# Norms' sums of squares: four groups of 32 output rows in place of four rows

## The diff under test

The four pieces of a half go to output rows 0 to 31, 32 to 63, 64 to 95 and 96 to 127, each from the same 128x32 stationary operand of ones. The root and the reciprocal are taken on 128 rows in place of 4, and the table that spreads them has 128 rows, of which each 32nd holds ones. For the heads, pieces t and t + 4 share a group of 32 rows, so that two rounds of four matmuls accumulate; root, reciprocal and spread table go from 16 rows to 128. Tables and tiles in SBUF change shape with it (`norm_tables`, and the same in two other places, cut below).

```diff
+GROUP = 32
 class RowNorm:
-        self.rows = rows or [ph.sb(f"{name}_rows{h}", [DT // 2, P]) for h in range(2)]
+        self.rows = rows or [ph.sb(f"{name}_rows{h}", [P, P]) for h in range(2)]
...
             for t in range(DT // 2):
-                last = self.nc.tensor.matmul(self.total[h][0:DT // 2, 0:P], self.pick[:, t, 0:DT // 2], self.sq[n % self.SQUARES][:, t * P:(t + 1) * P],
-                                             start=(k == 0 and t == 0), stop=(k + each == DT and t == DT // 2 - 1))
+                last = self.nc.tensor.matmul(self.total[h][GROUP * t:GROUP * (t + 1), 0:P], self.pick[:], self.sq[n % self.SQUARES][:, t * P:(t + 1) * P],
+                                             start=(k == 0), stop=(k + each == DT))
             last.then_inc(self.summed, 1)
...
-            self.nc.scalar.activation(self.rows[h][:], self.total[h][0:DT // 2, 0:P], ACT.Sqrt, scale=1.0 / (DT * P), bias=self.eps).then_inc(self.rooted[h], 1)
+            self.nc.scalar.activation(self.rows[h][:], self.total[h][:, 0:P], ACT.Sqrt, scale=1.0 / (DT * P), bias=self.eps).then_inc(self.rooted[h], 1)
...
-                last = self.nc.tensor.matmul(self.scale[h][:, t * P:(t + 1) * P], self.spread[0:DT // 2, t, :], self.rows[h][:], start=True, stop=True)
+                last = self.nc.tensor.matmul(self.scale[h][:, t * P:(t + 1) * P], self.spread[:, t, :], self.rows[h][:], start=True, stop=True)
...
 def norm_tables(nc, ph, consts, inside=None):
-        pick, spread = ph.sb("pick", [P, DT, DT]), ph.sb("spread", [DT, DT, P])
+        pick, spread = ph.sb("pick", [P, GROUP]), ph.sb("spread", [P, DT // 2, P])
...
 class HeadNorms:
-    ROWS = 2 * DT
+    COLS = 4
...
-        self.rows = tile("rows", [self.ROWS, P], 1, 0)
-        self.pick = tile("pick", [P, 2, DT, self.ROWS], 1, 4 * P)
-        self.spread = tile("spread", [self.ROWS, DT, P], 0, 4 * S)
+        self.rows = tile("rows", [P, P], 1, 0)
+        self.pick = tile("pick", [P, 2, 2, GROUP], 1, 4 * P)
+        self.spread = tile("spread", [P, DT, P], 0, 4 * S)
...
             for t in range(DT):
-                last = self.nc.tensor.matmul(self.bank[0:self.ROWS, 0:P], self.pick[:, kind, t, :], self.sq[:, t * P:(t + 1) * P],
-                                             start=(t == 0), stop=(t == DT - 1))
+                rows, again = slice(GROUP * (t % self.COLS), GROUP * (t % self.COLS + 1)), t // self.COLS
+                last = self.nc.tensor.matmul(self.bank[rows, 0:P], self.pick[:, kind, again, :], self.sq[:, t * P:(t + 1) * P],
+                                             start=(again == 0), stop=(again == 1))
...
-            self.nc.scalar.activation(self.rows[:], self.bank[0:self.ROWS, 0:P], ACT.Sqrt, bias=1e-6).then_inc(self.rooted, 1)
+            self.nc.scalar.activation(self.rows[:], self.bank[:, 0:P], ACT.Sqrt, bias=1e-6).then_inc(self.rooted, 1)
...
 def arrays_of(a, layers=(1, 2, 3)):
-    out["pick_rows"], out["spread_rows"] = np.tile(eye.reshape(1, DT * DT), (P, 1)), np.repeat(eye, P, axis=1)
+    spread_rows = np.zeros((P, DT // 2, P), np.float32)
+    for t in range(DT // 2):
+        spread_rows[GROUP * t, t, :] = 1.0
+    out["pick_rows"], out["spread_rows"] = np.ones((P, GROUP), np.float32), spread_rows.reshape(P, DT // 2 * P)
...
+    for t in range(DT):
+        row = GROUP * (t % 4) + 2 * (t // 4)
+        spread_heads[row, t, 0:64] = 1.0
+        spread_heads[row + 1, t, 64:] = 1.0
```

More of the change, by code:

```diff
@@ L905, in norm_tables @@
     if inside is None:
-        pick, spread = ph.sb("pick", [P, DT, DT]), ph.sb("spread", [DT, DT, P])
+        pick, spread = ph.sb("pick", [P, GROUP]), ph.sb("spread", [P, DT // 2, P])
     else:
-        pick, spread = inside("pick", [P, DT, DT], 4 * S + HALF), inside("spread", [DT, DT, P], 5 * S)
+        pick, spread = inside("pick", [P, GROUP], 4 * S + HALF), inside("spread", [P, DT // 2, P], 5 * S)
     landed = ph.sem("tables_landed")
@@ L912, in loads @@
         yield -41.0
-        sp.dma_start(pick[:].rearrange("p a b -> p (a b)"), consts["pick_rows"]).then_inc(landed, 16)
+        sp.dma_start(pick[:], consts["pick_rows"]).then_inc(landed, 16)
         sp.dma_start(spread[:].rearrange("p a b -> p (a b)"), consts["spread_rows"]).then_inc(landed, 16)
@@ L1503, in fast_lead @@
     norm = RowNorm(nc, ph, "lead", consts, tables, tuple([bank[i] for i in pair] for pair in banks), x, x, g, None, 1e-5, centre_at, scale_at, step,
-                   sums=(block_sum, None), sq=sq, halves=halves, rows=[inside(f"rows{h}", [DT // 2, P], 4 * S + HALF + (h + 1) * P) for h in range(2)])
+                   sums=(block_sum, None), sq=sq, halves=halves, rows=[inside(f"rows{h}", [P, P], 4 * S + HALF + (h + 1) * P) for h in range(2)])
     return norm, table_loads, bank, inside
@@ L5643, in third_feed_forward @@
         left_end, end = plan.end(downs[-1], "A22"), plan.end(downs[-1], "S4")
-        end_pick, end_spread = inside("end_pick", [P, DT, DT], 4 * S + HALF), inside("end_spread", [DT, DT, P], 5 * S)
+        end_pick, end_spread = inside("end_pick", [P, GROUP], 4 * S + HALF), inside("end_spread", [P, DT // 2, P], 5 * S)
         end_landed, out_stored = ph.sem("end_tables_landed"), ph.sem("out_stored")
@@ L5648, in third_feed_forward @@
                        sq=[inside(f"end_sq{i}", [P, HALF], i * HALF) for i in range(RowNorm.SQUARES)],
-                       rows=[inside(f"end_rows{h}", [DT // 2, P], 4 * S + HALF + (h + 1) * P) for h in range(2)])
+                       rows=[inside(f"end_rows{h}", [P, P], 4 * S + HALF + (h + 1) * P) for h in range(2)])
         ends = {"A12": ("B11", 0, left), "A22": ("B21", 1, left), "S1": ("B22", 1, right), "S4": ("B12", 0, right)}
@@ L5727, in end_tables @@
                     sp.wait_ge(weights.used, plan.pos[downs[-1], "A22"] + 1)
-                    sp.dma_start(end_pick[:].rearrange("p a b -> p (a b)"), consts["pick_rows"]).then_inc(end_landed, 16)
+                    sp.dma_start(end_pick[:], consts["pick_rows"]).then_inc(end_landed, 16)
                     sp.dma_start(end_spread[:].rearrange("p a b -> p (a b)"), consts["spread_rows"]).then_inc(end_landed, 16)
@@ L6235, in arrays_of @@
     out = {"xT": a["x"][0].T.reshape(DT, P, S).transpose(1, 0, 2).reshape(P, DT * S)}
-    eye = np.eye(DT, dtype=np.float32)
-    out["pick_rows"], out["spread_rows"] = np.tile(eye.reshape(1, DT * DT), (P, 1)), np.repeat(eye, P, axis=1)
-    whole, split = np.zeros((P, DT, 2 * DT), np.float32), np.zeros((P, DT, 2 * DT), np.float32)
-    for t in range(DT):
[L6240 to L6244, removed]
+    spread_rows = np.zeros((P, DT // 2, P), np.float32)
+    for t in range(DT // 2):
+        spread_rows[GROUP * t, t, :] = 1.0
+    out["pick_rows"], out["spread_rows"] = np.ones((P, GROUP), np.float32), spread_rows.reshape(P, DT // 2 * P)
+    whole, split = np.zeros((P, 2, GROUP), np.float32), np.zeros((P, 2, GROUP), np.float32)
+    spread_heads = np.zeros((P, DT, P), np.float32)
+    for again in range(2):
+        whole[:, again, 2 * again:2 * again + 2] = 1.0
+        split[0:64, again, 2 * again] = 1.0
+        split[64:, again, 2 * again + 1] = 1.0
+    for t in range(DT):
+        row = GROUP * (t % 4) + 2 * (t // 4)
+        spread_heads[row, t, 0:64] = 1.0
+        spread_heads[row + 1, t, 64:] = 1.0
+    out["pick_heads"] = np.stack([whole, split], axis=1).reshape(P, 4 * GROUP)
+    out["spread_heads"] = spread_heads.reshape(P, DT * P)
     columns, squares = {}, causal_squares()
```

## The computation

```python
def layer_norm(x, g, b):
    mu = jnp.mean(xf, axis=-1, keepdims=True)
    var = jnp.mean(jnp.square(xf - mu), axis=-1, keepdims=True)
    y = (xf - mu) * lax.rsqrt(var + LN_EPS)
    return (y * g + b).astype(x.dtype)

def rms_norm(x, g):
    y = xf * lax.rsqrt(jnp.mean(jnp.square(xf), axis=-1, keepdims=True) + RMS_EPS)
    return y * g

o_na = rms_norm(o_na, na_norm_g[l])          # heads of 64 features
...
x = layer_norm(x + mix, ln1_g[l], ln1_b[l])  # 1,024 features
```

## The kernel as it stood

| what | before |
|---|---|
| median of 3 runs | 3811.18 us (3807.59 to 3816.7) |
| the profiled execution: its own time, span | 3816.7 us, 3816.9 us |
| TensorE matmul, weight load: busy share of the span | 95%, 75% |
| VectorE, ScalarE, GpSimd: busy share | 64%, 44%, 19% |
| L823 (sums of squares of the token norms), matmul records | 512 |
| L5133 (sums of squares of the head norms), matmul records | 192 |
| granted TensorE clock | 0.9 of full speed or more in all 40 slices |

### Profiler output for the unedited kernel

One profiled execution on the slowest core, in us unless ns is written; L12 is line 12 of the kernel. 1 busy time (PEld: TensorE's weight loads), 2 busy tenths in 40 slices (PEclk: granted clock), 3 DMA queues, 4 the chain that ended last, 5 costly groups with the idle time before them and its releaser, 6 DMA issues. The chain is left out here.

```text
span 3816.9 us, 54173 instructions
## 1 busy us (share of the span) xinstructions
PE 3618.1 (95%) x20016; PEld 2851.5 (75%) x20016; DVE 2439.4 (64%) x4243; ACT 1694.5 (44%) x3208; POOL 715.0 (19%) x506
## 2 busy tenths in 40 slices
PE   8999999998998887999999989999988888999998
PEld 5787778785766775888887857777777766888886
DVE  3344344675365757877768873666666658877777
ACT  4365222434466515333334363555623325556443
POOL 1000056243001214322220050000043321000113
PEclk9999999998999999999999999999989999999998
DMA  2100168462112112465547422112211106987662
GB/s 91 33 28 28 64 226 294 136 201 82 50 44 62 51 39 100 178 206 210 182 166 248 141 54 59 50 53 67 78 51 49 56 22 214 356 293 254 215 204 97
DMA packets 229754, 480.13 MB, mean 126 GB/s; under 512 B 31696, under 2 KB 45328, under 8 KB 229496
## 3 DMA queue, kind: packets, MB, share of 16 engines
q1 hardware_dynamic: 229496, 476.72, 37.1%
HBM read 349.16 MB, written 129.44 MB: 125 GB/s over the span
## 5 line engine op out<-in xcount | busy, mean ns | idle before, releaser
L1828 PE MATMUL b_ffn_space<-b_ffn_in_hi,b_ffn_wh 128*128 128x512 f32 x1932 | 755.7, 391 | 10.4 <-DVE b_ffn_in_x_low L1303 5.4
L1830 PE MATMUL b_ffn_space<-b_ffn_in_hi,b_ffn_wl 128*128 128x512 f32 x1932 | 752.7, 390 | 0.0
L1828 PEld LDWEIGHTS b_ffn_space<-b_ffn_in_hi,b_ffn_wh 128*128 128x128 f32 x1932 | 363.1, 188 | 94.4 <-issue 11.2
L1829 PE MATMUL b_ffn_space<-b_ffn_in_x_low,b_ffn_wh 128*128 128x512 f32 x1104 | 429.6, 389 | 0.0
L1830 PEld LDWEIGHTS b_ffn_space<-b_ffn_in_hi,b_ffn_wl 128*128 128x128 f32 x1932 | 363.2, 188 | 75.7
L1829 PE MATMUL b_ffn_space<-b_ffn_in_own_low,b_ffn_wh 128*128 128x512 f32 x828 | 323.2, 390 | 0.0
L1829 PEld LDWEIGHTS b_ffn_space<-b_ffn_in_x_low,b_ffn_wh 128*128 128x128 f32 x1104 | 207.2, 188 | 42.6 <-issue 0.2
L1887 ACT ACTIVATE b_ffn_wh<-b_ffn_raw 128x512 fp32r<-128x512 f32 (+1 forms) x188 | 113.5, 612 | 224.1 <-PE b_ffn_space L1830 222.9
L1829 PEld LDWEIGHTS b_ffn_space<-b_ffn_in_own_low,b_ffn_wh 128*128 128x128 f32 x828 | 155.9, 188 | 31.9
L1713 ACT ACTIVATE b_ffn_wh<-b_ffn_raw 128x512 fp32r<-128x512 f32 x224 | 135.1, 623 | 87.2 <-PE b_ffn_space L1830 87.1
L1719 DVE TENSOR_TENSOR b_ffn_wl<-b_ffn_raw,b_ffn_wh 128x512 fp32r<-128x512 f32 x224 | 161.8, 723 | 14.5 <-ACT b_ffn_wh L1713 13.6
(11 more groups left out here) (741 smaller groups left out, 8927.9 us busy)
## 6 DMA issues: line engine op xcount, KB each, us to landing
b_ffn_raw<-w SPq DMA_DIRECT2D x96, 256.0 KB, 4.1
b_ffn_raw<-w_ffn SPq DMA_DIRECT2D x44, 512.0 KB, 4.2
sums_ahead<-sgu_blocks SPq DMA_DIRECT2D x40, 512.0 KB, 5.9
b_ffn_raw<-sums_ahead SPq DMA_DIRECT2D x80, 256.0 KB, 4.4
sgu_blocks<-w SPq DMA_DIRECT2D x24, 512.0 KB, 6.6
b3f_y<-w SPq DMA_DIRECT2D x24, 512.0 KB, 6.6
b_ffn_sums<-b3f_y SPq DMA_DIRECT2D x24, 512.0 KB, 4.6
b_ffn_raw<-b_ffn_sums SPq DMA_DIRECT2D x48, 256.0 KB, 4.7
```

The lines of the kernel that those rows point to most:

```text
L1828: self.nc.tensor.matmul(acc, self.weights.wh[w][:, wk], high[:, k], start=(k == 0), stop=False)
L1829: self.nc.tensor.matmul(acc, self.weights.wh[w][:, wk], low[:, k], start=False, stop=False)
L1830: last = self.nc.tensor.matmul(acc, self.weights.wl[w][:, wk], high[:, k], start=False, stop=(k == self.plan.rows(s) - 1))
```

## Forecast, written ahead of the run

TensorE, busy 95% of the span, was taken to bound the kernel. Of 35 us freed in the sums 18 were kept, less 2 for larger tables: 16 us less, 3795 us, range 3780 to 3809.

## Measured

Change in run time: -0.89%.

| | before | after |
|---|---|---|
| median of 6 runs each | 3813.2 us (3807.59 to 3823.3) | 3780.54 us (3777.93 to 3791.28) |
| ratio, 95% interval | | 0.9911 [0.9896, 0.9927] |
| profiled execution: its own time, span | 3816.7 us, 3816.9 us | 3791.28 us, 3789.8 us |

The kernel became 33 us faster, twice the 16 us that were forecast (3795 us); 3780.54 us is at the very edge of the range of 3780 to 3809. The profiled execution of the kernel after is the longest of its six, most likely because TensorE's granted clock was 0.81 in one stretch that holds no norm; the first fence has that stretch, 72.6 us where before took 60.1 at 1.00.

What follows compares the result with a forecast made beforehand.

Steps and rivals of the forecast that it cites:

- Square root, reciprocal and spreading: In all norms, going from 4 or 16 rows to 128 at the same width was priced at nothing.
- side by side: Sums of squares: four row groups overlap, about 40 ns a record, eight records 0.45 us in place of 1.04, 0.6 less.
- the head norms' sums: A head norm's sixteen records fall from 2.1 us by 1.3; 11 jobs in the neighbourhood attention give 14 us.
- about half is kept: Of 35 us freed in the sums, 18 stay, since TensorE soon waits for ScalarE's squares or VectorE.
- the 5 us expected where TensorE waits for GpSimd's sums: Where TensorE waits for GpSimd's sums, only a half's last group counts: 8 times 0.6, 5 us.
- the tables: Larger spread and head tables cost perhaps 2 us where the first sum waits for them.
- the way to a slower kernel: Weight loads take turns, so four groups gain nothing; larger tables delay six stages about 1.5 us each: 3820 us; slower 0.07.

Runs made afterwards that it cites:

- the head norms alone: `HeadNorms` and its tables as after the change, `RowNorm` as in the kernel before; 3797.61 us against 3816.19, ratio 0.9959.

## Looking back

### Why the prediction came out at half the gain

**The main cause.** The change made the kernel 33 us faster (3813.2 to 3780.54 us) by two effects in TensorE's order, and the prediction had one. The sums: matmuls that write four different groups of 32 output rows run side by side, so that a group of eight records takes 0.42 us in place of 1.04. With a 32-column operand but all pieces in one group of rows (and a 32-row spread), nothing of the gain was left (3815.65 against 3816.19 us). The spread: with 128 rows in its stationary operand in place of 4 or 16, the eight records of a spread take 0.39 us less of the order at the full clock. With that alone, the sums in one group, the kernel took 3806.27 us against 3818.14, 12 us less. What remains for the sums, 33 less 12, is some 21 us. That is a difference of two measurements, each uncertain by 5 us or so, and not a run of its own; two groups of 32 rows, with a spread as slow as before, gave 10 to 13 us. The difference also takes the spread to give as much beside grouped sums as alone. In the token norms it did not: their 14 spreads were busy 22.1 us after where they had been 16.7 (16.3 with the spread changed alone), as six of them now ran at a granted clock of 0.50 to 0.53 and took 1.6 to 2.1 us, where before one of these six had run below 0.9 (1.9 us at 0.63). How the gain of the token norms divides between sums and spread stays open.

**The step that failed: "Square root, reciprocal and spreading go from 4 or 16 rows to 128 at the same width, so I price them at nothing."** For root and reciprocal it held: in the neighbourhood attention the root took 266 ns before and 278 after, the reciprocal 934 and 948. For the spread it failed. Its cost was read as that of its columns, and the rows of a stationary operand were taken to be free. They are not when a short operand stands between full ones: 4, 16, 32 and 64 rows all took 1.08 to 1.09 us from the spread's start to the next matmul's, and 128 rows took 0.81. At full clock the difference is 0.39 us a spread with the way in, at most 15 us for 38 spreads, since a spread that stands between narrow sums in place of full matmuls gains nothing (two of the third head stage took 1.08 us before and 1.09 with the spread changed alone); the run with the spread alone gained 12. It is paid at the changeovers from full operands to short ones and back: 0.09 us ahead of the first record, 0.10 between the first and the second, 0.17 between the last and the next matmul, and 0.02 behind that, while all other records start 0.11 us apart with short operands and full ones. The Trainium skill has a rule for this, in "TensorEngine Tiling (Array Packing)", Key Properties: a change of tiling mode, as from a 128-row operand to one of 64 rows or fewer, drains the engine. The trace agrees, with all of the 0.39 us at the two changes.

**Right: side by side.** The prediction took 67 ns a record from matmuls that already wrote two groups of 64 rows, forecast 0.45 us for a group of eight and 0.6 us less between its neighbours; measured were 0.42 us and 0.61. With two groups of 32 rows it was 0.63 us. The Trainium skill says as much in "TensorE: Matmul & The Clock Gate", Part 3 (Packing small matmuls): outputs at different groups of 32 partitions land in different columns of the array, and three such tiles gave 2.38 times the speed. Here four gave 21.1 over 7.1, 3.0 times, in busy time.

**Right: the head norms' sums.** Forecast were 1.3 us a job, 14 us in the neighbourhood attention; its sums' busy time fell by 14.0 us.

**Near: about half is kept.** The prediction counted 35 us of freed time in the sums and kept 18. The sums gave some 21 us, by the difference above. Of the 5 us expected where TensorE waits for GpSimd's sums little came: the two stages with half of those waits, the post norm and the third head stage, became 0.9 us shorter and 0.2 us longer. The waits that it named came: in the token norms the sums' busy time fell by 42.8 us (78.4 to 35.6), but TensorE then waited 18.2 us longer for GpSimd's pair sums (45.0 to 63.2) and 4.7 us longer for ScalarE's squares (6.7 to 11.4). In the neighbourhood attention TensorE had been busy almost without a gap, 358.89 of 360.50 us before; after, it was busy 339.50 of 345.30, so its idle time rose from 1.6 to 5.8 us. The stretch became 15.2 us shorter, 6.6 of it by the spread alone (353.9 us) and so some 8.6 by the sums, of 14 freed. With two groups and the spread as slow as before, 7.5 us were gained there (353.0 us), of 9.4 freed (21.1 to 11.7).

```profile
2354.30:2714.80 360.50, 358.89 (x2251) 261.00 (x2250) 235.04 (x482) 214.46 (x420) 0.00 (x0) 1.00 0.17 55
```

```profile
2353.90:2699.20 345.30, 339.50 (x2252) 248.55 (x2251) 234.49 (x482) 214.32 (x420) 0.00 (x0) 1.00 0.18 57
```

The first of these two rows is the windows view of the kernel before, the second that of the kernel after (busy time of TensorE's matmuls second): VectorE and ScalarE work as long as they did, in 15 us less.

**Near: the tables.** Forecast were 2 us for the larger tables. The waits of the token norms' first sums for them grew from 14.8 us to 18.1 (the DMA rows: 10.7 and 4.1 before, 9.2 and 8.9 after).

**Did not come: the way to a slower kernel.** Weight loads of 32 columns took 106 to 110 ns at the full clock, where those of 4 and 16 had taken 82 to 98, but they did not take turns: in the left norm the eight loads of a group took 0.16 us together, where they had taken 0.74.

### What to carry to other kernels

A matmul's price in a full stream is read from the start of the matmul before it to the start of the second one behind it, not from its busy time: the spreads of the neighbourhood attention fell by 1.5 us in busy time, and by 8.6 us (22 at 0.39) in the order, of which the stretch gained 6.6 with the spread changed alone. Where small matmuls stand between full ones, first ask whether they can use all 128 rows of the array (here with zeros, at the price of larger tables), then whether their outputs can go to different groups of 32 rows, so that they run side by side. What a short operand costs here lies at the changeovers, once for a group of matmuls and not once for each. When one change touches both ends of a chain, take each alone: the run that put all pieces into one group of rows took back the spread's 128 rows too, and only the run with the 128-row spread and the sums in one group told the two apart.

### What the runs showed of the hardware that had not been expected

**Rows of the stationary operand.** A float32 spread of 128 columns takes 1.08 to 1.09 us for eight records with 4, 16, 32 or 64 rows, and 0.81 us with 128, between the same matmuls at the full clock. The length of a weight load does not show it (187 ns for 16 rows, 192 for 128), but its start does: 128 rows were loaded 0.23 us ahead of the first matmul, fewer rows only with it. The sums, with 4 to 32 output rows a matmul, show the same changeovers in both kernels: 0.32 us ahead of a group in the left norm, and 0.20 between its last record and the next matmul, of 0.36 us for the whole group after.

**Other narrow matmuls join in.** In the first head stage the products with 16 output rows (L2055) and the sums now overlap, as the timeline of the kernel after shows:

```profile
25.72 0.59 PE L2055 MATMUL b_head_bank<-b_h,b_head_wr 128*16 128x512 f32 x1
25.73 0.42 PE L824 MATMUL b_head_bank<-b_head_pre_sq,b_head_pick 128*32 128x128 f32 x6
26.15 0.59 PE L2055 MATMUL b_head_bank<-b_h,b_head_wr 128*16 128x512 f32 x1
```

By these records, six of a group's eight start beside the first record of a 16-row matmul, ahead of its second. The stage became 5.5 us shorter (66.3 to 60.8; 64.7 to 66.7 in the three experiments that left these sums ungrouped). How much of that the overlap gave was not separated.

**The clock where TensorE idles more.** In the third head stage TensorE's sums wait for GpSimd. Freed there, TensorE worked 105.41 us of 120.70 in place of 109.28 of 120.50, and the granted clock of the stretch fell from 0.97 to 0.87 of full speed; the stretch gained nothing. The three kernels with grouped token sums took 120.4 to 120.7 us at 0.87 to 0.89, and the three experiments without groups there 119.0 to 119.1 at 0.97 to 0.99; but the kernel before itself took 120.5 at 0.97, so that a loss of the whole stretch by the clock is not shown. For single spreads it is: two of the stage's four ran at 0.50, the lower of the clock's two levels (1.2 GHz), after TensorE had waited for GpSimd's sums ahead of it, and took 2.01 us to the next matmul. At 1.00 the same two took 1.08 before, and 1.09 with 128 rows and the sums in one group. One of them before, then after, then the windows view of the latter:

```profile
2228.67 1.15 PE L846 MATMUL b_head_bank<-b_head_last_rows,b_head_spread 4*128 4x128 f32 x8 [0.69 <-DVE b_head_last_rows L837]
```

```profile
2228.99 2.08 PE L847 MATMUL b_head_bank<-b_head_last_rows,b_head_spread 128*128 128x128 f32 x8 [0.97 <-DVE b_head_last_rows L838]
```

```profile
2229.00:2231.00 2.00, 2.00 (x8) 1.78 (x9) 0.49 (x1) 0.63 (x1) 1.59 (x2) 0.50 0.00 0
```

The clock was not full everywhere before the change either: three of the forty slices of its page show 0.8.

```profile
PEclk9999999998999999999999999999989999999998
```

The windows view of the third head stage after, and with the head norms alone:

```profile
2174.20:2294.90 120.70, 105.41 (x471) 68.11 (x470) 88.31 (x138) 73.67 (x121) 56.21 (x44) 0.87 0.22 58
```

```profile
2167.80:2286.80 119.00, 107.81 (x471) 71.25 (x470) 90.80 (x138) 73.65 (x121) 56.26 (x44) 0.99 0.21 57
```
